# Attention in matmuls of 32 weight columns, two heads per pair of slots, with the row sums apart

**Profiler page.** The page is one execution under the profiler, slowest core; times in us unless marked ns, Lnnn a source line. Parts: engine busy times, 40 slices in busy tenths (PEclk is TensorE's granted clock), DMA queues, the critical chain, the costliest instruction groups (busy, mean ns, idle before and its releaser), DMA issues.

```text
span 1645.1 us, 27085 instructions; the slowest of 8 cores (1635.6 to 1645.1 us)
## 1 busy us (share of the span) xinstructions
PE 1544.0 (94%) x8224; PEld 701.9 (43%) x8224; DVE 926.3 (56%) x1238; ACT 1418.8 (86%) x1728; POOL 233.9 (14%) x195
## 2 busy tenths in 40 slices
PE   3889999999997999999999999999999999999995
PEld 1334444444433444444444444444444444444441
DVE  6768878877868642223662212565222386656547
ACT  3588888888775999999899999999999988999992
POOL 2134454444663000000000000000000000000000
PEclk9999999999997999999999999999999999999997
DMA  7963334334206211221102222111121102333334
GB/s 183 198 200 97 122 125 151 104 110 139 68 31 155 93 32 61 95 80 43 46 24 86 72 77 71 33 39 52 58 96 58 39 20 76 135 124 125 132 116 154
DMA packets 41690, 153.05 MB, mean 93 GB/s; under 512 B 5328, under 2 KB 5968, under 8 KB 39120
## 3 DMA queue, kind: packets, MB, share of 16 engines
q1 hardware_dynamic: 40544, 143.85, 27.0%
q0 software_dynamic: 1008, 7.47, 2.8%
HBM read 105.82 MB, written 52.95 MB: 97 GB/s over the span
## 4 chain that ended last, share of the span: by engine, by line
PE 85%; DVE 5%; DMA 4%; issue 3%; ACT 1%; SPq 0%; DVEq 0%; POOL 0%; ACTq 0%; POOLq 0%
PE psx L1052 28%; PE psx L1075 27%; PE psx L912 13%; PE psx L1033 6%; DMA xt<-xt 2%; PE psx L973 2%; PE psx L983 2%; PE psx L925 2%; PE psx L962 1%; PE psx L942 1%; DMA tab_spill<-sin 1%; DVE rc L1448 1%; DMA wq<-wq 1%; PE psx L1022 1%; PE psx L936 1%
## 5 line engine op out<-in xcount | busy, mean ns | idle before, releaser
L1195 ACT ACTIVATE pt<-psx 128x1024 bf16<-128x1024 f32 (+1 forms) x1088 | 1034.8, 997 | 62.6 <-PE psx L1052 43.1
L1052 PE MATMUL psx<-qr,kt 128*128 128x512 bf16 (+3 forms) x2304 | 650.5, 362 | 10.1 <-ACT pt L1195 2.6
L1075 PE MATMUL psx<-pt,vp 128*128 128x512 bf16 (+3 forms) x2304 | 634.6, 362 | 6.1 <-DVE ya L1441 5.8
L1052 PEld LDWEIGHTS psx<-qr,kt 128*128 128x128 bf16 x2304 | 202.1, 97 | 278.2 <-issue 192.7
L1075 PEld LDWEIGHTS psx<-pt,vp 128*128 128x128 bf16 x2304 | 219.5, 98 | 236.8 <-issue 9.8
L1401 DVE TENSOR_TENSOR rr<-psx,xo 128x512 f32<-128x512 f32 x128 | 87.9, 690 | 392.1 <-PE psx L1033 391.5
L1542 POOL TENSOR_TENSOR ps<-px,eb 128x512 bf16<-128x512 f32 x128 | 170.1, 1348 | 180.6 <-ACT px L1165 153.6
L1033 PE MATMUL psx<-wo,g 128*128 128x512 bf16 x512 | 189.7, 384 | 5.2 <-DVE g L1428 2.6
L912 PE MATMUL psx<-ho,w3g 128*128 128x512 bf16 x512 | 120.7, 380 | 2.0 <-DVE qst L1327 1.9
L1448 DVE RECIPROCAL rc<-rc 128x256 f32<-128x256 f32 x64 | 111.7, 1746 | 1.5
L1440 DVE COPY rc<-psx 64x512 f32<-64x512 f32 x64 | 44.1, 688 | 75.4 <-PE psx L1075 73.9
(11 more groups left out here) (129 smaller groups left out, 1391.0 us busy)
## 6 DMA issues: line engine op xcount, KB each, us to landing
xt<-xt SPq DMA_DIRECT2D x15, 2048.0 KB, 9.6
xo<-x_own SPq DMA_DIRECT2D x32, 512.0 KB, 4.4
r_spill<-rr SPq DMA_DIRECT2D x32, 512.0 KB, 2.9
xo<-r_spill SPq DMA_DIRECT2D x32, 512.0 KB, 4.0
out<-ob SPq DMA_DIRECT2D x32, 512.0 KB, 2.7
q_spill<-qst SPq DMA_DIRECT2D x32, 256.0 KB, 3.5
g_spill<-sg SPq DMA_DIRECT2D x16, 512.0 KB, 4.1
qr<-q_spill SPq DMA_DIRECT2D x32, 256.0 KB, 3.4
```

The costliest lines, as they stand in the source:

```text
L1052: m = e.matmul(PSX[k % 2][:, o:o + 512 - c0], lhsT=KT[hh][:, kb * 128:(kb + 1) * 128], rhs=QR[m_ % 4][:, hh, c0:512], start=True, stop=not ...
L1075: m = e.matmul(acc[:, c0:512], lhsT=VP[:, kb, hh:hh + 2, :], rhs=PT[k % 3][:, t, at:at + 512 - c0], start=(s == 0 and n == 0), stop=(s == ...
L1195: e.activation(out=PT[k % 3][:, :, 0:w], in_=PSX[k % 2][:].rearrange("p (a b) -> p a b", a=2)[:, :, 0:w], func=AF.Exp).then_inc(s_exp, 1)
```

**Old kernel.**

- Time, three runs: 1643.4, 1670.23, 1816.09 us
- Profiled execution: its own time, and its span: 1646.64 us, 1645.1 us
- Spans of the 8 cores: 1635.6 to 1645.1 us
- Busy over the span: PE, ACT, DVE, POOL: 1544.0, 1418.8, 926.3, 233.9 us
- From 900 to 1050 us (150 us): PE, ACT, DVE busy: 149.71, 146.14, 36.80 us
- Granted TensorE clock there, as a share of full speed: 1.00
- L1033, output projection 128x512, all 512 of them: 189.7 us busy
- Chain that ended last: PE, DVE, ACT: 85%, 5%, 1%

**Computes.**

```python
def mla_group(q_lat, kv_lat, k_rope, ...):
    q = (rmsnorm(q_lat) @ w_q_b).reshape(B, S, 8, 96)        # 64 plain + 32 rotary
    kv = (rmsnorm(kv_lat) @ w_kv_b).reshape(B, S, 8, 128)    # 64 for keys, 64 for values
    # per head, causal:
    s = (q_nope @ k_nope.T + q_pe @ k_pe.T) * scale
    p = softmax(where(mask, s, -inf))
    return p @ v

y = concatenate([o_a, o_b], axis=-1) * silu(gate)            # o_b: window attention, 8 heads
x = x + y @ w_out
return rmsnorm(x, final_norm)
```

**Change tried.** Every matmul of 128 weight columns in the second stage becomes four of 32 weight columns, each writing its own 32 partitions of the bank. Slots of a chunk alternate between the two heads. For a pair of slots the values take four 32-column matmuls per key block (2 heads x 2 halves of 64 value columns), and the row sums take four more per piece (2 heads x 2 key blocks, 32 columns of ones); values and sums have one bank each. The sums of the two key blocks come in two halves of the partitions, and GpSimd joins them (VectorE for the last chunk). Scores go round five banks, a slot using two halves, so every fifth slot's pair of banks is 4 and 0 and its exponential is two instructions. `PT` has five buffers in place of three. Filler work has one bank in place of two. The first pair of heads is gated and projected among the early pieces (5 pieces per early group, 3 per late one, both 4 before).

```diff
-        slots = [(p, j, hh, s) for p, j in chunks for hh in range(2) for s in range(4 * j + 3)]
+        slots = [(p, j, hh, s) for p, j in chunks for s in range(4 * j + 3) for hh in range(2)]
+        FB, VB, TB = 5, 6, 7
+        def score_half(k, u):
+            return (2 * k + u) % 5, (2 * k + u - 5) // 2
...
             def scores(k):
-                if k >= 2:
-                    q.wait_ge(s_exp, k - 1)
...
-                for t in range(2):
+                for u in range(2):
+                    t, (bk, old) = u, score_half(k, u)
+                    if old >= 0:
+                        q.wait_ge(s_exp, old + 1)
                     for kbs, c0, at in pieces:
-                        m = e.matmul(PSX[k % 2][:, o:o + 512 - c0], lhsT=KT[hh][:, kb * 128:(kb + 1) * 128], rhs=QR[m_ % 4][:, hh, c0:512], ...)
+                        for c in range(4):
+                            rows, k0 = slice(32 * c, 32 * c + 32), kb * 128 + 32 * c
+                            m = e.matmul(PSX[rows, o:o + 512 - c0], lhsT=KT[hh][:, k0:k0 + 32], rhs=QR[m_ % 4][:, hh, c0:512], ...)
...
+            def products(d):
+                q.wait_ge(s_exp, 2 * d + 2)
+                for n, t in enumerate((1, 0)):
+                    for i, (kbs, c0, at) in enumerate(pieces):
+                        for c in range(4):
+                            hh, half = c % 2, c // 2
+                            m = e.matmul(bank(VB)[32 * c:32 * c + 32, c0:512], lhsT=VP[:, kbs[t], 2 * hh, 32 * half:32 * half + 32],
+                                         rhs=PT[(2 * d + hh) % 5][:, t, at:at + 512 - c0], ...)
+            def sums(d):
+                for i, (kbs, c0, at) in enumerate(pieces):
+                    for c in range(4):
+                        hh, t = c % 2, c // 2
+                        m = e.matmul(bank(TB)[32 * c:32 * c + 32, c0:512], lhsT=VP[:, kbs[t], 1, 0:32],
+                                     rhs=PT[(2 * d + hh) % 5][:, t, at:at + 512 - c0], ...)
...
-            for k in range(NS):
-                if k + 2 < NS:
-                    scores(k + 2)
-                ... (values and sums of slot k: 128 columns, both key blocks)
-                for en in fill[k]:
+            scores(2)
+            for d in range(NS // 2):
+                scores(2 * d + 3)
+                products(d)
+                scores(2 * d + 4)
+                sums(d)
+                for en in fill[2 * d] + fill[2 * d + 1]:
                     filler(en)
...
             (ScalarE)
-                e.activation(out=PT[k % 3][:, :, 0:w], in_=PSX[k % 2][:].rearrange("p (a b) -> p a b", a=2)[:, :, 0:w], func=AF.Exp).then_inc(s_exp, 1)
+                for part, src in slot_scores(k, w):
+                    m = e.activation(out=PT[k % 5][:, part, 0:w], in_=src, func=AF.Exp)
+                m.then_inc(s_exp, 1)
...
             (GpSimd, per chunk)
+                e.tensor_copy(out=SWP[:], in_=R[64:128, :]).then_inc(s_sm, 1)
+                e.tensor_tensor(out=R[0:64, :], in0=R[0:64, :], in1=SWP[:], op=ALU.add).then_inc(s_sm, 1)
+                e.tensor_copy(out=R[64:128, :], in_=R[0:64, :]).then_inc(s_sm, 1)
```

More of the change, by code:

```diff
@@ L384, in build @@
     with ExitStack() as st:
-        PSX = [st.enter_context(nc.psum_tensor("psx%d" % i, [128, 1024], F32)) for i in range(4)]
+        PSX = st.enter_context(nc.psum_tensor("psx", [128, 4096], F32))
         def bank(i):
-            return PSX[i // 2][:, (i % 2) * 512:(i % 2) * 512 + 512]
+            return PSX[:, i * 512:i * 512 + 512]
         def sem(name):
@@ L482, in build @@
         JNK = pb.get("jnk", [128, 1024], BF16)
-        RC = pb.get("rc", [128, 512], F32)
-        YA = pb.get("ya", [128, 512], F32)
+        YA = [pb.get("ya%d" % i, [128, 512], F32) for i in range(2)]
         SS4 = pb.get("ss4", [128, 2, 3, 2], F32)
-        PT = [SB("pt%d" % i, [128, 2, 512], BF16, pt_off + 2048 * i) for i in range(3)]
+        PT = [SB("pt%d" % i, [128, 2, 512], BF16, pt_off + 2048 * i if i < 4 else pt4_off) for i in range(5)]
         s_cin = sem("const_loaded")
@@ L541, in build @@
         s_exp = sem("probs_made")
-        s_pv = sem("pv_done")
-        s_af = sem("accumulator_read")
+        s_pv = sem("values_then_sums_accumulated")
+        s_af = sem("accumulators_read")
+        s_sm = sem("row_sum_joined")
+        s_gal = sem("first_pair_gate_loaded")
+        s_ga = sem("first_pair_y_gated")
         s_yn = sem("y_norm_step")
-        s_ff = {b: sem("filler_in_bank%d" % b) for b in (0, 1, 2, 3, 6, 7)}
-        s_fr = {b: sem("filler_bank%d_read" % b) for b in (0, 1, 2, 3, 6, 7)}
+        s_ff = {b: sem("filler_in_bank%d" % b) for b in range(8)}
+        s_fr = {b: sem("filler_bank%d_read" % b) for b in range(8)}
         s_gy = sem("mla_y_gated")
@@ L612, in build @@
         fill = {k: [] for k in range(-1, NS + 1)}
[L613 removed]
+        gy_at, ga_at, on_at, ob_at = {}, {}, {}, {}
         last_piece = {}
@@ L636, in pe_units, with last_pc @@
             pieces, diag = slot_pieces(k)
-            return sum(4 * (0.4167 * (512 - c0) + 2.5) + (56.0 if diag else 0.0) for _, c0, _ in pieces)
+            return sum(3.5 * (0.4167 * (512 - c0) + 2.5) + (80.0 if diag else 0.0) for _, c0, _ in pieces)
+        def last_pc(kind):
+            return 4 if kind == "os" else 2
         UNIT, LEAD = 216.0, 500.0
@@ L645, in split_free @@
         def split_free(n):
-            return os_from if n < n_os else sidx[(3, later[split[n][1]], 1, last_slot(later[split[n][1]]))] + 7
+            return os_from if n < n_os else sidx[(3, later[split[n][1]], 1, last_slot(later[split[n][1]]))] + 12
         cut = os_to
         share = {}
-        for part, (lo, hi, more) in enumerate(((0, cut, 4 * n_os + len(keys) - 4), (cut, NS - 10, 4 * (len(split) - n_os) + 8))):
+        for part, (lo, hi, more) in enumerate(((0, cut, 5 * n_os + len(keys) - 16), (cut, NS - 20, 3 * (len(split) - n_os) + 16))):
             share[part] = (sum(pe_units(k) for k in range(lo, hi)) + UNIT * more) / sum(act_units(k) for k in range(lo, hi))
         debt, at_split, at_piece, open_bank = 0.0, 0, 0, None
-        ready = {6: 0.0, 7: 0.0}
+        ready = {FB: 0.0}
         now, reader = 0.0, 0.0
@@ L711, in build @@
             last_piece[("op", 4 * NSL - 4 + g // 2)] = NS
-            b = (6, 7, 0, 1, 2, 3)[g % 6]
+            b = (5, 1, 2, 3, 4, 0, 6, 7)[g]
             fb[("op", NSL - 1, g // 2, g % 2)] = (b, taken[b])
             taken[b] += 1
-        tail = [(g, pc) for g in range(6) for pc in range(3)] + [(g, 3) for g in range(6)] + [(g, pc) for g in (6, 7) for pc in range(4)]
+        tail = [(g, pc) for g in range(8) for pc in range(2)] + [(g, 2) for g in range(8)]
         for g, pc in tail:
@@ L864, in sync_prog @@
                 events.append((-1 if m < 4 else last_piece[halves[4 * (m - 4) + 3]], 1, "g", m))
+            for m in range(NSL):
+                events.append((-1 if m == 0 else last_piece[("os", 4 * m - 1)], 1, "a", m))
             for m in range(2 * NOB):
@@ L1016, in filler @@
                     p, t = en[1], en[2]
-                    m = e.matmul(b, lhsT=WKV[:, 128 * p:128 * p + 128], rhs=KVN[:, t * 512:(t + 1) * 512], start=True, stop=True)
+                    for c in range(4):
+                        w0 = 128 * p + 32 * c
+                        m = e.matmul(b[32 * c:32 * c + 32, :], lhsT=WKV[:, w0:w0 + 32], rhs=KVN[:, t * 512:(t + 1) * 512], start=True, stop=True)
                 elif en[0] == "v":
@@ L1020, in filler @@
                     for w in range(4):
-                        c0 = t * 512 + w * 128
-                        m = e.matmul(b[:, w * 128:(w + 1) * 128], lhsT=KVN[:, c0:c0 + 128], rhs=WKV[:, 512 + 128 * p:512 + 128 * p + 128],
-                                     start=True, stop=True)
+                        for c in range(4):
+                            c0 = t * 512 + w * 128 + 32 * c
+                            m = e.matmul(b[32 * c:32 * c + 32, w * 128:(w + 1) * 128], lhsT=KVN[:, c0:c0 + 32], rhs=WKV[:, 512 + 128 * p:512 + 128 * p + 128],
+                                         start=True, stop=True)
                 else:
@@ L1026, in filler @@
                     q.wait_ge(s_wo, 16)
-                    if en[0] == "os":
-                        g, kc = j, 4 + pc
-                        q.wait_ge(s_gl[g % 4], 16 * (g // 4 + 1))
-                    else:
[L1031 to L1034, removed]
+                    if en[0] == "os" and pc < 4:
+                        kc, Y = 4 + pc, G[j % 4][:, pc, :]
+                        q.wait_ge(s_gl[j % 4], 16 * (j // 4 + 1))
+                    elif en[0] == "os":
+                        kc, Y = 0, GA
+                        q.wait_ge(s_ga, j + 1)
+                    else:
+                        kc, Y = pc + 1, G[(NSL + j) % 4][:, pc + 1, :]
+                        q.wait_ge(s_gy, j + 1 if j < NSL - 1 or pc < 2 else NSL + 1 + i // 2)
+                    for c in range(4):
+                        c0 = i * 128 + 32 * c
```

(110 more changed lines are left out.)

64 lines of the change are left out of this document (45 added, 19 removed).

**Predicted.** The prediction took TensorE and ScalarE as both nearly full in the attention, so only ScalarE's idle time could return: 1645 - 47 idle + 26 split exponentials = 1624, plus 4 for stalls: 1628 us, range 1600 to 1675.

**Outcome.** New time over old: 0.9859, so faster.

The kernel takes 1620.0 us (median of 5 runs; the kernel before 1644.4). The ratio is 0.9859, with a 95% interval of 0.9846 to 0.9872: 1.4% faster. The profiled execution spans 1622.9 us on its slowest core, 1605.2 to 1622.9 over the eight (before: 1635.6 to 1645.1).

The account below looks back on a forecast made before the run.

Parts of the forecast that it names:

- Whatever TensorE saves can give back only that idle time: Attention: both engines nearly full, so savings could return only the 62.6 us ScalarE idles before exponentials, 43.1 ended by scores.
- ScalarE's extra work: Every fifth of 1088 slots has its exponential split in two, costing 1.10 instead of 0.977 us: +26 us.
- Idle time before the exponentials: ScalarE's idle time in the attention shrinks from 62.6 to about 15 us, as scores run further ahead: -47.
- Four 32-column matmuls side by side cost one step of 0.22 us: TensorE in attention: four 32-column matmuls cost the same as one of 128 columns, so scores keep their cost.
- the sums save an eighth of TensorE's matmul time: Values with sums go from four steps to three per pair of slots' halves, saving 115 us of TensorE.
- The rival: 32-column pairs have a 0.054 us floor; masks, narrow pieces, value building cost 150 us more: about 1685 us; over 2% slower: 0.16.
- The 4 us added for stalls at the single filler bank and the single accumulators: Stalls at these banks, which VectorE must empty, add 4 us to the sum of 1624.
- The end of the kernel: The closing chain of VectorE stays within 2 us of its former length.

**Why the prediction was right, and which of its terms were not.**

The forecast was 1628 us, 1% faster, in a range of 1600 to 1675; measured were 1620.0 us against 1644.4, 1.4% faster. The sum came out near by luck, because two wrong terms cancelled: the two together were forecast at -21 us and measured at -18.6, but ScalarE's work was 58 us less than forecast and its idle time 60 us more.

The main cause of the gain: two limits on ScalarE's exponentials lay close together, and the change takes both away. One is TensorE, which was booked full by eight steps of 0.216 us per pair of slots with the filler work, with 12 us of gaps in 1103 us of attention: 1.02 us per exponential in the mean. The other is the ring of score banks: from one exponential to the next that uses the same banks it takes 1.86 us at its shortest in the kernel before, and 1.89 with scores in 32 columns. With four banks two slots share that, 0.93 to 0.95 us each, where ScalarE by itself needs 0.904. With the short sums in 32 columns but four score banks the kernel took 1.0004 of the time before. With five banks but eight steps in 128 columns it took 1.0011. With both it takes 0.9859, and the median distance of exponentials falls from 1.022 to 0.904 us.

That each alone leaves the time where it was does not mean that each is worth nothing. The 32 columns that the short sums need cost 29 us by themselves: the kernel before, rewritten in them, had an attention of 1129 to 1135 us in place of 1103. The changed kernel with four banks, so with seven steps, had 1100 to 1107 on the same cores. So the shorter sums gave back about 30 us (these two kernels differ in the order of the heads and in buffers too) and just paid for the columns, and the fifth bank then brought another 30, to a median of 1073 us. Without the shorter sums the fifth bank brought only 2 to 5 us in 128 columns, and about 7 in 32 (1125 us with the change and its sums issued twice, against 1132). TensorE had to get its slack first.

Point by point:

- "Whatever TensorE saves can give back only that idle time" of 62.6 us: wrong. This is the step that failed. The 0.977 us taken as ScalarE's price back to back was already paced by TensorE and the banks, since its records overlap. Unhindered exponentials of 1024 elements start 0.904 us apart and halves 0.477, so all of them need about 1024 x 0.904 + 64 x 0.477 = 956 us, an estimate, where they were busy for 1034.8.
- ScalarE's extra work, forecast +26 us: measured -32.0 (1034.8 to 1002.8). A split exponential costs 2 x 0.477 = 0.954 us against 0.904, so 0.05 us and not 0.12: 11 us over 218. The other 43 us of difference are hidden waiting that went.
- Idle time before the exponentials, forecast to fall from 62.6 to 15: measured 76.0. TensorE has slack on average, yet it stops 14 to 18 times per core, 18 to 31 us in all, for blocks of its own instructions. The forecast had no term for this. With the bulk transfers of the attention cut to 16 elements a row the idle time was 46.8 us, the late blocks 3 to 6, and the kernel took 0.969 of the time before. So late instructions and what follows from them cost about 20 us of the 50 that were to be had: the median attention was 1103 us before, 1073 with the change and 1054 with the change and the small transfers. The other 46.8 us of idle time seem to lie at the first, short chunks, in waits for VectorE's results in front of the projection, and in slots with bunched filler work; this was not tested.
- Four 32-column matmuls side by side cost one step of 0.22 us: right; the changed kernel's groups start 0.216 us apart. That the sums save an eighth of TensorE's matmul time behind scores and values was right too: with the sums issued twice, and so eight steps again, the attention grew from a median of 1073 us to 1125. The forecast of 115 us for it was of TensorE's own time; the attention got 52 of it, for ScalarE then sets the pace.
- But 32 columns are not free: they cost those 29 us, 15 to 19 of them in waits for late instruction blocks. The forecast's sum had no term for this, and its rival named another reason.
- The rival, a floor near 0.054 us for a weight load and matmul of 32 columns, which would have made the masks and narrow pieces dear: it did not hold. Value building is 16 such pairs of 128 moving columns, and they start 13 ns apart in the mean, a quarter of the 56 ns of a 128-column one.
- The 4 us added for stalls at the single filler bank and the single accumulators: the right size. TensorE's waits for VectorE in the attention grew from 10 us to between 12 and 16.
- The end of the kernel, forecast within 2 us: it grew by 3 (29.4 to 32.5 us behind the last exponential).

The Trainium skill, "Runtime: NRT & Kernel Launch", section "Instruction fetch mechanics", says that instructions are refilled in blocks of 16 KiB, of 256 instructions, and that crossing a block's end is "mostly hidden". The trace agrees on the blocks (188 packets of 16 KB in place of 73) and on most of them being hidden; the 14 to 18 late ones per core differ from it, and here the measurement decides.

**What to carry to other kernels.**

Do not take an engine's busy time as its own price: compare the distance of starts in a stretch where nothing keeps it waiting (0.904 us here) with the mean (0.977 here), and the difference is waiting that the idle column hides. When two engines hand buffers round a ring, divide the full round trip (1.89 us here) by the slots in flight; half a slot more was worth 30 us, but only once the other engine had slack, and 2 to 7 us without it, so two limits this close are to be lifted together. And when a step alone measures as nothing, ask whether a gain in it has just paid for a cost (30 and 29 us here) before calling it worthless. Count instructions, too, when a matmul is cut in four: the array does the same work in the same time, but 2.8 times the matmuls have to be fetched through the DMA engines that carry the data.

**What the runs showed of the hardware.**

- Changing the weight shape between 128 and 32 columns costs TensorE about 0.1 us each way (0.309 us between starts into 32 columns and 0.32 to 0.33 back, in place of 0.216 to 0.226); with four changes per pair of slots the kernel was 5.7% slower than before, in spite of its shorter sums.
- Four matmuls of 32 columns run side by side also when they are short: 13 ns per pair of weight load and matmul at 128 moving columns, where a pair of 128 columns takes 56. The Trainium skill, "TensorEngine Tiling (Array Packing)", section "Theoretical Speedup", gives up to four times for a dimension of 32 or less; the trace agrees.
- TensorE can run out of instructions: on core 4 of the changed kernel it stood still for up to 3.7 us at a time, and went on 1.2 to 1.6 us behind the landing of a 16 KB block; before each of the ten stops over 1.6 us the DMA engines had been 84 to 100% busy for 4 us.
- Such a stop lowers the clock as well. The changed kernel's stretches around the one at 732 us (us, busy of PE, PEld, DVE, ACT and POOL, PEclk, DMA share, GB/s):

```profile
720.00:732.00 12.00, 11.97 (x268) 6.84 (x260) 6.14 (x7) 11.72 (x17) 2.49 (x3) 1.00 0.38 95
732.00:736.00 4.00, 0.62 (x15) 0.23 (x11) 0.44 (x2) 1.01 (x2) 0.00 (x0) 1.00 0.54 216
736.00:740.00 4.00, 4.00 (x60) 2.18 (x56) 0.00 (x0) 2.21 (x4) 0.00 (x0) 0.58 0.02 4
740.00:752.00 12.00, 11.91 (x214) 5.38 (x208) 2.55 (x4) 12.00 (x16) 0.00 (x0) 1.00 0.01 1
```

After 3.4 us at rest TensorE works for most of the next 4 us at the lower of its two levels, a granted clock of 0.58 in the mean, and then at 1.00 again. ScalarE, which had run out of scores, is busy for only 2.21 of those 4 us.
